# A two-layer decoder trunk on one core: other orders of loads, low halves and gate rows at five places

## The edit

1. First attention loop: SyncE loads a head's gate weights as soon as those of the head before have been split, not after that head's last gate product. In head 0, VectorE makes the low half of tile 4 before the convolution taps, not after; ScalarE's second tanh follows tile 5 instead of tile 4.
2. Gate rows: the rounding and low half of the first q and k go behind the exponential and logarithm, and behind the running maximum; TensorE takes the transposes of the `a` rows after 12 tiles of the output-gate block instead of 9.
3. Loads around the output matrix: the next loads of `y` (f = 0) and of `h` (f = 1) no longer wait for the store of the seventh row pair; reading the first row pair of the second half back goes behind all loads of `y`, and so does the last store.
4. Low halves before the pairs of the output matrix: the third weight half and the low half of a sum go ahead of the last two first tiles.
5. Layer 2: the third weight block is rounded and split before most of the forget-gate rows, and the sum of squares in `two_blocks` comes after step 11 instead of 13.

```diff
--- before.py
+++ after.py
@@ -414,10 +414,16 @@
                 sp.wait_ge(slot_lo, prod(PAIRS - 1, 4) + 1)
                 load_half(1)
 
+            def load_gate_weights(h):
+                sp.dma_start(flat(wg[:, :, :]),
+                             gate_weights[ds(h, 1)].rearrange("a p n -> (a p) n")).then_inc(wg_loaded, 16)
+
             def load_head(h):
                 first = isinstance(h, int) and h == 0
                 if not first:
                     load(h * 2, 0)
+                    sp.wait_ge(wg_lo, h)
+                    load_gate_weights(h)
                     sp.wait_ge(qkv_mm, h * (2 * QT + CT) - CT)
                     if isinstance(h, int) and h == AH - 1:
                         sp.wait_ge(last_stored, 32)
@@ -432,10 +438,8 @@
                 for i in range(2):
                     sp.wait_ge(xm_stored[i], h * 32 + 32)
                 load_x(h, xmr, xm_d, xmr_loaded)
-                if not first:
-                    sp.wait_ge(gate_mm, h * (2 * QT + CT))
-                sp.dma_start(flat(wg[:, :, :]),
-                             gate_weights[ds(h, 1)].rearrange("a p n -> (a p) n")).then_inc(wg_loaded, 16)
+                if first:
+                    load_gate_weights(0)
 
             for i in range(X_PARTS):
                 w = HK // X_PARTS
@@ -742,30 +746,28 @@
                     if u < HK - 3:
                         load_rest(f, u + 2)
                 store_sum(f, HK - 2)
-                stored(f, HK - 2)
+                pool.wait_ge(prod_done, out_prod(f, last, 0) + 1)
                 if f == 0:
-                    pool.wait_ge(prod_done, out_prod(0, last, 0) + 1)
                     load_y(1, 0, 0, 0, Y_FIRST)
-                    load_rest(1, 0)
                 else:
-                    pool.wait_ge(prod_done, out_prod(1, last, 0) + 1)
                     load_h(0, 5)
                 pool.wait_ge(prod_done, out_prod(f, last, 1) + 1)
                 load_rest(f, HK - 1)
-                if f:
-                    pool.wait_ge(stage_loaded, 16 * 12)
-                    pool.wait_ge(prod_done, out_prod(1, last, 3) + 1)
-                    load_h(6, 6)
-                else:
+                if f == 0:
                     pool.wait_ge(prod_done, out_prod(0, last, 2) + 1)
                     load_y(1, 1, 1, 0, Y_FIRST)
                     pool.wait_ge(prod_done, out_prod(0, last, 3) + 1)
                     load_y(1, 1, 0, 0, Y_FIRST)
-                store_sum(f, HK - 1)
-                if f == 0:
                     pool.wait_ge(stage_loaded, 16 * 8)
                     for half, tokens in ((0, 0), (1, 1), (1, 0)):
                         load_y(1, half, tokens, Y_FIRST, HK)
+                    stored(0, HK - 2)
+                    load_rest(1, 0)
+                else:
+                    pool.wait_ge(stage_loaded, 16 * 12)
+                    pool.wait_ge(prod_done, out_prod(1, last, 3) + 1)
+                    load_h(6, 6)
+                store_sum(f, HK - 1)
 
 
             pool.wait_ge(f_row, 7)
@@ -976,7 +978,7 @@
                         round_w(h * 2 + 2, 0)
                     if j == 2 * QT + 1 and not (isinstance(h, int) and h == AH - 1):
                         high_xc(h + 1)
-                    if first and j in (2, 4):
+                    if first and j in (2, 5):
                         p = 1 if j == 2 else 0
                         tanh_tile(PAIRS - 1, PAIRS // 2 + 1, p, 2)
                     if j == NJ - 1:
@@ -994,18 +996,19 @@
                 head_a1(h)
             head_a1(AH - 1)
 
+            def round_qk(h):
+                act.wait_ge(qk_loaded, h * 16 + 16)
+                act.activation(flat(qkh[:, :, :]), flat(qk2[:, :, :]), ACT.Copy).then_inc(qk_hi, 1)
+
             def gates():
 
                 act.wait_ge(grow, 3)
                 act.activation(gr["e"][:, :], gr["abs"][:, :], ACT.Exp, scale=-1.0).then_inc(gexp, 1)
                 act.wait_ge(gexp, 1)
                 act.activation(gr["e"][:, :], gr["e"][:, :], ACT.Ln, bias=1.0).then_inc(gexp, 1)
+                round_qk(0)
                 act.wait_ge(grow, 10)
                 act.activation(gr["floor"][:, :], gr["m"][:, :], ACT.Exp, scale=-1.0).then_inc(gexp, 1)
-
-            def round_qk(h):
-                act.wait_ge(qk_loaded, h * 16 + 16)
-                act.activation(flat(qkh[:, :, :]), flat(qk2[:, :, :]), ACT.Copy).then_inc(qk_hi, 1)
 
             def round_v(h):
                 act.wait_ge(v_loaded, h * 32 + 32)
@@ -1085,7 +1088,6 @@
             round_w(A2_0 + 2, 0)
             o_gate(0, 0, 1, ax[1], False)
             round_w(A2_0 + 3, 1)
-            round_qk(0)
             gates()
             o_gate(0, 0, 2, ax[0])
             act.activation(vh[0:MROWS, 0, :], rstd[0:MROWS, 0:DV], ACT.Copy, scale=0.0).then_inc(zeroed, 1)
@@ -1239,11 +1241,11 @@
             inv_sqrt(halves(ax[0]), RT[:, :], 1.0 / D, rtmp[:, :], AH + 2, two, ln_ready, rstd_ready)
 
 
+            round_w(B1_0 + 2, B1_0 % 2)
             act.wait_ge(f_row, 3)
             act.activation(fg["e"][:, :], fg["abs"][:, :], ACT.Exp, scale=-1.0).then_inc(gexp, 1)
             act.wait_ge(gexp, 4)
             act.activation(fg["l1"][:, :], fg["e"][:, :], ACT.Ln, bias=1.0).then_inc(gexp, 1)
-            round_w(B1_0 + 2, B1_0 % 2)
             act.wait_ge(xl_ready, 8 * HK + KT)
             for i in range(2):
                 act.wait_ge(rb_stored[i], 16 * HK)
@@ -1667,8 +1669,9 @@
                 low_w(h * 2 + 2, 0)
                 if first:
                     finish_tile(PAIRS - 1, 0, 1, 2)
+                low_qkv(h, 4)
+                if first:
                     taps_tile(PAIRS // 2 + 1, 0, 2, range(TAPS - 1))
-                low_qkv(h, 4)
                 low_qkv(h, 5)
                 if first:
                     finish_tile(PAIRS - 1, 0, 0, 2)
@@ -1708,7 +1711,6 @@
                                      op0=ALU.mult, op1=ALU.max).then_inc(grow, 1)
             dve.memset(gr["one"][:, :], 1.0).then_inc(grow, 1)
             low_w(A2_0 + 3, 1)
-            low_qk(0)
             dve.wait_ge(gexp, 2)
             dve.scalar_tensor_tensor(out=gr["lf"][:, :], in0=gr["f"][:, :], scalar=0.0, in1=gr["e"][:, :],
                                      op0=ALU.min, op1=ALU.subtract).then_inc(grow, 1)
@@ -1720,6 +1722,7 @@
             dve.tensor_tensor_scan(gr["M"][:, :], gr["one"][:, :], gr["a"][:, :], 0.0, ALU.mult, ALU.max).then_inc(grow, 1)
             dve.wait_ge(grow, 8)
             dve.tensor_scalar(gr["negm"][:, :], gr["M"][:, :], -1.0, None, ALU.mult).then_inc(grow, 1)
+            low_qk(0)
             dve.tensor_tensor(gr["m"][:, :], gr["B"][:, :], gr["M"][:, :], ALU.add).then_inc(grow, 1)
 
             dve.wait_ge(a_tr, 1)
@@ -2070,9 +2073,9 @@
                 first_tiles(f, 0)
                 lows_first(f, HK - 1)
                 t_out(f, 0, False)
-                first_tiles(f, 1)
                 low_out(f, 0, 2)
                 lows_sy(f, 2)
+                first_tiles(f, 1)
                 for n in range(OUT_PAIRS):
                     pair_out(f, n)
             low_h(range(8, 12))
@@ -2089,6 +2092,7 @@
             dve.wait_ge(blk_done, B1_0 + 1)
             dve.wait_ge(rstd_ready, AH + 1)
             dve.tensor_tensor(two(fg["f"][:, :]), halves(mm[1], HT, BH), two(RT[0:BH, :]), ALU.mult).then_inc(f_row, 1)
+            low_w(B1_0 + 2, B1_0 % 2)
             dve.wait_ge(f_row, 1)
             dve.tensor_scalar(fg["f"][:, :], fg["f"][:, :], bf[:, 0:1], None, ALU.add).then_inc(f_row, 1)
             dve.wait_ge(f_row, 2)
@@ -2102,7 +2106,6 @@
             dve.tensor_tensor_scan(fg["c"][:, :], fg["one"][:, :], fg["lf"][:, :], 0.0, ALU.mult, ALU.add).then_inc(f_row, 1)
             dve.wait_ge(f_row, 6)
             dve.tensor_scalar(fg["negc"][:, :], fg["c"][:, :], -1.0, None, ALU.mult).then_inc(f_row, 1)
-            low_w(B1_0 + 2, B1_0 % 2)
             dve.wait_ge(grow_stored, 48)
 
             def softmax_in(p_, i):
@@ -2294,7 +2297,7 @@
                 if k == KT - 1:
                     i.then_inc(blk_done, 1)
 
-            BEHIND, SUM_AT = 8, 13
+            BEHIND, SUM_AT = 8, 11
 
             def two_blocks(b, par_, ps, spans, fresh):
 
@@ -2577,9 +2580,9 @@
 
             gates()
             pe.wait_ge(ot_ready, 1)
-            block_a(A2_0 + 2, 0, ax[0], range(0, 9))
+            block_a(A2_0 + 2, 0, ax[0], range(0, 12))
             a_columns()
-            block_a(A2_0 + 2, 0, ax[0], range(9, KT))
+            block_a(A2_0 + 2, 0, ax[0], range(12, KT))
             pe.wait_ge(ot_ready, 3)
             for j in range(3):
                 scores_a2(0, j)
```

## The program it belongs to

```python
h = concat([meta, x])                       # 528 x 2048
# layer 1 (mLSTM)
x_m, o_pre, z = split(rmsnorm(h) @ w_in, 3)  # 2048 x 12288
x_c = silu(causal_conv(x_m))
q, k, v = x_c @ w_q, x_c @ w_k, x_m @ w_v    # per head: 512 -> 256, 256, 512
gates = q @ gw_q + k @ gw_k + v @ gw_v + b_gate   # summed over heads, 16 rows
ig, lf = gates[:8], log_sigmoid(gates[8:])
hh = mlstm(q, k, v, ig, lf)
y = (norm(hh * sigmoid(o_pre)) * head_norm + skip * x_c) * silu(z)
h = h + y @ w_out                            # 4096 x 2048
# layer 2 (FoX)
q, k, v, f, z = split(rmsnorm(h) @ w_in)     # 2048 x 8208
c = cumsum(log_sigmoid(f + b_f))
o = softmax(norm(q) @ norm(k).T + c_q - c_k, causal) @ v
h = h + (o * silu(z)) @ w_out
out = rmsnorm(h)[16:]
```

## Where the time went without the edit

| what | value |
|---|---|
| time, median of 3 | 2948.73 us (2945.94 to 2949.04) |
| profiled execution, its own time | 2946.24 us |
| its span | 2944.3 us |
| PE busy | 2843.4 us (97%) |
| DVE busy | 1903.6 us (65%) |
| ACT busy | 1225.4 us (42%) |
| POOL busy | 225.7 us (8%) |
| mean granted clock of TensorE | 0.992 |
| PE waits for the first sum of squares, once | 20.3 us |

### Its profile

How to read it: one execution, slowest core, us unless ns; L and a number is a source line. 1 busy time by engine, 2 the same in 40 slices (tenths; PEclk the granted TensorE clock), 3 DMA queues, 4 the chain that set the end, 5 groups by cost and what they waited for, 6 DMA issues and landing times.

```text
span 2944.3 us, 52637 instructions
## 1 busy us (share of the span) xinstructions
PE 2843.4 (97%) x20861; PEld 2702.1 (92%) x20861; DVE 1903.6 (65%) x2587; ACT 1225.4 (42%) x1599; POOL 225.7 (8%) x319
## 2 busy tenths in 40 slices
PE   6999999998999999999999999999999999999997
PEld 6899999998998999999999999899899898998786
DVE  7999999986564566656679889354454454544532
ACT  5444444444553443334343444433333433434322
POOL 0000000000000221122200000000000000000121
PEclk9999999999999999999999999999999999999998
DMA  4344444455554445444535545222222222222322
GB/s 175 132 144 149 140 137 143 151 174 207 211 215 164 148 161 172 138 154 154 173 122 178 176 137 182 98 90 79 75 90 89 78 83 84 75 93 75 131 86 85
DMA packets 87289, 393.51 MB, mean 134 GB/s; under 512 B 10880, under 2 KB 12032, under 8 KB 63008
## 3 DMA queue, kind: packets, MB, share of 16 engines
q1 hardware_dynamic: 60288, 277.98, 26.9%
q0 software_dynamic: 26704, 114.17, 11.4%
q10 hardware_dynamic: 208, 0.14, 0.0%
HBM read 326.35 MB, written 65.90 MB: 133 GB/s over the span
## 4 chain that ended last, share of the span: by engine, by line
PE 41%; DVE 4%; issue 2%; DMA 2%; ACT 1%; ACTq 0%; DVEq 0%; POOL 0%; POOLq 0%
PE mm L2281 31%; PE ax L2477 2%; PE mm L2645 2%; PE ax L2622 2%; PE mm L2622 2%; PE ax L2645 1%; DVE w_lo L1862 1%; DMA x_f<-h_scratch 1%; DVE tw L1922 0%; PE mm L2321 0%; PE ax L2682 0%; PE ax L2735 0%; ACT w_hi L1143 0%; DMA x_f<-y_scratch 0%; DMA w_raw<-in_slots_dram 0%
## 5 line engine op out<-in xcount | busy, mean ns | idle before, releaser
L2281 PE MATMUL mm<-xl,w_hi 128*128 128x264 f32 (+1 forms) x1824 | 504.0, 335 | 7.3 <-DVE w_lo L1375 6.1
L2281 PE MATMUL mm<-xh,w_hi 128*128 128x264 f32 (+1 forms) x1824 | 498.8, 332 | 4.7 <-DVE xl L1387 3.7
L2281 PE MATMUL mm<-xh,w_lo 128*128 128x264 f32 (+1 forms) x1628 | 466.5, 333 | 0.0
L1375 DVE TENSOR_TENSOR w_lo<-w_raw,w_hi 128x2048 fp32r<-128x2048 f32 x133 | 304.5, 2290 | 85.0 <-ACT w_hi L801 85.0
L2330 PE MATMUL mm<-xq,w_hi 128*128 128x264 f32 x2112 | 345.7, 285 | 0.0
L2281 PEld LDWEIGHTS mm<-xh,w_hi 128*128 128x128 f32 x1824 | 306.0, 189 | 40.4 <-DVE xl L1387 3.5
L2281 PEld LDWEIGHTS mm<-xl,w_hi 128*128 128x128 f32 x1824 | 303.6, 189 | 38.6 <-issue 8.1
L801 ACT ACTIVATE w_hi<-w_raw 128x2048 fp32r<-128x2048 f32 x133 | 253.6, 1907 | 125.1 <-PE mm L2281 115.1
L2281 PEld LDWEIGHTS mm<-xh,w_lo 128*128 128x128 f32 x1628 | 276.7, 189 | 30.4
L2330 PEld LDWEIGHTS mm<-xq,w_hi 128*128 128x128 f32 x2112 | 293.6, 189 | 0.5
L2381 PE MATMUL mm<-s,w_hi 128*128 128x264 f32 x1344 | 246.5, 284 | 5.0 <-DVE w_lo L1407 5.0
(11 more groups left out here) (411 smaller groups left out, 6110.1 us busy)
## 6 DMA issues: line engine op xcount, KB each, us to landing
w_raw<-in_weights_dram SPq DMA_DIRECT2D x132, 1024.0 KB, 4.8
w_raw<-in_slots_dram SPq DMA_DIRECT2D x184, 512.0 KB, 3.6
xm_scratch<-pad POOLq DMA_DIRECT2D x32, 264.0 KB, 3.1
xc_whole<-xc_scratch SPq DMA_DIRECT2D x8, 1056.0 KB, 6.9
xm_whole<-xm_scratch SPq DMA_DIRECT2D x8, 1056.0 KB, 4.8
qk_scratch<-qkv POOLq DMA_DIRECT2D x8, 1056.0 KB, 11.7
qk_whole<-qk_scratch POOLq DMA_DIRECT2D x8, 1056.0 KB, 5.2
xc_load<-xc_scratch POOLq DMA_DIRECT2D x32, 264.0 KB, 3.9
```

The lines of the kernel that those rows point to most:

```text
L1375: dve.tensor_tensor(w_lo[par_][:, :], w_raw[par_][:, :], w_hi[par_][:, :].bitcast(F32), ALU.subtract).then_inc(w_lo_ready, 1)
L2281: i = pe.matmul(ps[:, at:at + n], w, v[:, t0:t0 + n], start=first and k == 0, stop=last and k == 2)
```

## Timing with the edit

The kernel now needs 0.96% less time.

The changed kernel takes 2918.98 us (median of 4 runs, 2918.51 to 2921.29) against 2948.0 us, the median of the three runs above and a fourth: ratio 0.9904, 95% interval 0.9887 to 0.9921, or 23 to 33 us less. The forecast was 2934.5 us, with 2929 to 2942 as its range: the direction held, and the gain was twice the forecast one.

The account below looks back on a forecast made before the run. TensorE, busy for 97% of the span, was taken as the limit. Closed waits of 2.3 + 2.5 + 4 + 2 + 1.8 + 3.6 = 16.2 us, less about 2 us, took 2948.73 to 2934.5 us, within 2929 to 2942.

Parts of the forecast that it names:

- The six waits that the forecast had summed: TensorE gaps in heads 0 and 1, gate rows, between output-matrix halves, two around layer 2's start: 16.2 us before 2 off.
- Only waits that close are worth anything: Whole kernel: TensorE is busy 97% of the span, so only its gaps that close and aren't reopened later count.
- TensorE's own work at the output matrix: Output-matrix products: no term, since the change was said to move work and remove none.
- The reordered low halves ahead of the pairs are worth nothing: Before the output-matrix pairs: VectorE keeps the same work up to the fourth product, so nothing was given.
- The last load of y has less traffic beside it: 2 us.: Between output-matrix halves: TensorE waits 3.37 us behind an 8.98 us load; less traffic beside it gains 2 us.
- Heads 0 and 1: 2.3 and 2.5 us.: Attention loop: waits of 3.12 us for a low half and 2.71 us for gate weights gain 2.3 and 2.5 us.
- The transposes of the gate rows: 4 us of 5.16: Gate rows: low half and rounding move away, three more tiles run first; the scores' later low half limits it to 4 us.
- Ahead of layer 2: 1.8 and 3.6 us.: Earlier loads of h close most of 2.13 us; the ready third weight block closes nearly all of 3.81 us.
- The 2 us taken off for waits that move on: Whole kernel: about 2 us subtracted from the 16.2 us sum for waits that move to the next operand.
- The way to slower: Output matrix: late last store and row-pair readback hold second-half sums, losing all gains and some 8 us: 2957 us; slower 0.03.

## Review

### Why the prediction was right in its direction and wrong in its size

The kernel got 29 us faster (23 to 33), and the forecast was 14. The main cause: TensorE, which is busy for 97% of the span, lost 17.0 us of waits and 9.9 us of its own work in the profiled execution. The six waits that the forecast had summed gave 13.0 us of this, near its 14. What it lacked are 4.4 us of waits at the pairs of output tiles, which it had put at nothing, and the 9.9 us of TensorE's own work, for which it had no term. Most of the 9.9 us came from the clock: TensorE no longer falls to 1.2 GHz behind the waits that closed.

- **Only waits that close are worth anything.** This step failed most. The forecast summed the lengths of waits and had no term for what follows one. In the kernel before, the granted clock was 0.61 in the 4 us behind the 3.12 us wait of head 0, and 0.57 and 0.63 behind the two waits at the start of layer 2; in the changed kernel it is 1.00 in all three places. In the three stretches around the first two heads, the gate rows and the start of layer 2 the mean granted clock rose from 0.93, 0.99 and 0.95 to 1.00, and TensorE's own work fell by 7.6 us. With TensorE kept busy by dummy products in five of the waits of the kernel before, and no operand earlier, the clock stayed at 1.00 behind four of them, and the kernel became 4.2 us faster (2942.23 us, ratio 0.9982, 0.9973 to 0.9991); the mean clock of its 11 runs is 0.993 to 0.996, against 0.990 to 0.993 in 24 runs without the dummies. Behind the wait for the transposes of the gate rows and the one for the third weight block the clock fell in every kernel measured that leaves the wait open, five of each, and with the dummies in neither. So standing still causes the fall, but not each time: behind the same 3.1 us wait of head 0 the clock fell in three kernels that have it and stayed at 1.00 in two others. The Trainium skill, TensorE: Matmul & The Clock Gate, section "HAM oscillation — how this bites in real kernels", says of a kernel with a wait for data behind each burst of matmuls that every burst starts again at the throttled clock; this case agrees in part, with 0.61 behind the wait of head 0 in the kernel before and 1.00 behind it in those two.
- **TensorE's own work at the output matrix,** also a term at nothing: another 1.9 us came off there, with the clock as before; an estimate from the rows there, 0.24 us for each of eight closed waits beside their length, gives as much.
- **The reordered low halves ahead of the pairs are worth nothing, since VectorE has the same work up to the fourth product.** Wrong. The work is the same, but VectorE was idle for 4.64 us in the middle of it, waiting for a row pair from memory, while the third low half stood behind. With this order alone TensorE's waits at the pairs fell from 6.4 to 2.1 us, and the kernel took 2940.44 us, 6.0 less (2 to 8).
- **The last load of y has less traffic beside it: 2 us.** Wrong in its effect. The traffic did fall, from 380 to 326 GB/s in all during the load, but the load took 8.98 us before and 8.71 us in the changed kernel, and TensorE's wait went from 3.37 to 3.10 us. With the new loads alone the load took 9.60 us at 298 GB/s, the wait was 3.99 us, and the kernel showed no gain (2946.87 us, one run).
- **Heads 0 and 1: 2.3 and 2.5 us.** The waits were right: 3.12 fell to 0.85, and the 2.71 went. With this part alone the kernel took 2938.59 us, 7.9 less (5 to 12): in its trace 5 us of waits and 2.9 us of TensorE's own work in the same stretch.
- **The transposes of the gate rows: 4 us of 5.16, since the scores need the low half that comes later.** The transposes gained more, 4.85 us, and 1.54 us came back as a wait of the scores, so 3.3 us of waits are left; the forecast had the right side effect, by a longer path than it said: on VectorE the low half of q and k (2.34 us) now stands ahead of the row m, ScalarE waits 4.23 us for that row, and the tanh for which the scores wait comes behind it on ScalarE. In the changed kernel the stretch from head 1 to the scores got 5.0 us shorter with the clock. Alone, this part gave 3.5 us (2942.89 us): the scores started 5.2 us sooner, and the clock then fell to 0.57 over 4 us behind their wait, which left 3.7 us at the start of the output matrix.
- **Ahead of layer 2: 1.8 and 3.6 us.** The first wait fell by 1.28 us. The second went as forecast, with 0.42 us ahead of the next block. Together TensorE gained 6.2 us from the start of the two shifted blocks to the second head. The third weight block alone gave 4.2 us (2942.19 us).
- **The 2 us taken off for waits that move on** were about right in size: 1.54 us came back at the scores, part of which the 4 us above allowed for, 0.23 at the second of the two shifted blocks and 0.42 at the fourth weight block of layer 2.
- **The way to slower, a row pair that is read back late and holds the sums of the second half,** did not happen: in the steps of the second half of the changed kernel VectorE waits for ScalarE and TensorE alone, 1.38 us at the longest, as before.

What stays open: the parts alone add up to 21 us, the whole change gives 27 to 29. The intervals are too wide to say whether that is chance or the clock. In the profiled executions of two parts alone the clock fell at a wait where it stays up in the changed kernel, behind the scores and at the second head of layer 2, and took back 1.5 and 1.7 us. Open is also why the load of y does not get shorter, and what decides whether the clock falls behind a wait of 1 to 3 us.

### What to carry to other kernels

On an engine that is busy nearly all the time, price a wait as its length plus the slow work that may follow it: look at the granted clock in the few microseconds after it, in more than one trace, as the same wait can end either way. Slow work costs little where it runs into another wait: with only the heads changed, the clock fell at the start of the output matrix, ahead of a wait of 0.98 us that was then gone, and the lead only went from 7.7 to 7.5 us. Before calling a reorder on another engine worthless because its work is the same, look for that engine's own idle time inside the stretch; work moved into it is free. Less traffic beside a load is not yet a shorter load. And an operand that comes at its own date (here the gate weights) takes back what was won before it.

### What the runs showed of the hardware that was not expected

The clock doesn't fall behind the same wait every time. At the start of the output matrix, behind the same wait of 1.82 us, the granted clock was 1.00 over 7 us in the kernel before, in the changed one and with only the gate rows changed, and 0.76 with only the heads, only the low halves, only the loads or only layer 2 changed, and with the dummy products. In the changed kernel the 2.24 us wait of the scores left the clock at 1.00, while with only the gate rows changed the same wait was followed by 4 us at 0.57. Over whole runs this moves the mean: 0.990 to 0.993 in 43 runs of the kernel before, 0.994 to 0.995 in four of the changed one.
